# A weight ring that turns to three slots one unit earlier, and steps of VectorE and ScalarE put in another order, in a two-layer hybrid transformer kernel

### What is the reference?

```python
mod_lat = split(silu_c @ w_mod[l] + b_mod[l], 6)      # likewise mod_ctx from c_ctx
a_lat = modulate(x, norm1_g[l], mod_lat[0], mod_lat[1])   # rms_norm(x, g) * (1 + scale) + shift
a_ctx = modulate(h, norm1_g[l], mod_ctx[0], mod_ctx[1])
m_lat, m_ctx = token_mixers(a_lat, a_ctx, w_in[l], w_out[l], ...)  # attention, retention, Fourier
x = x + mod_lat[2] * m_lat
x = x + mod_lat[5] * sq_relu_mlp(modulate(x, norm2_g[l], mod_lat[3], mod_lat[4]), w_ff1[l], w_ff2[l])
if need_ctx:                                          # layer 0 only
    h = h + mod_ctx[2] * m_ctx
    h = h + mod_ctx[5] * sq_relu_mlp(modulate(h, norm2_g[l], mod_ctx[3], mod_ctx[4]), w_ff1[l], w_ff2[l])
def sq_relu_mlp(h, w1, w2): return square(relu(h @ w1)) @ w2
```

### What was edited?

- TAIL0, the first unit of the three-slot ring, moves from uf+64 to uf+63; the order of the slots, the units whose slot they take over and the counts of loads follow from that.
- ScalarE, layer 0: the high part of unit uf+3 is formed after the first hidden tile (relu 0) instead of between steps 5 and 6 of the context norm. Near the end of layer 0 the high parts, the squares for norm 4 and the steps of norm 3 stand in another order.
- VectorE and TensorE, layer 0 output projection: modulation chunk 9 is turned and reduced at tile 5 instead of tile 6, and the late modulation units follow one to a tile.
- VectorE, feed-forward halves with modulation: residual steps 2 and 3 come together, and modulation units 5 and 6 after them.
- TensorE, layer 1, before the feed-forward: it waits for the low part of unit uf+1 before the last keep_clock, which issues 6 matmuls instead of 4.

```diff
--- before.py
+++ after.py
@@ -301,7 +301,7 @@
 
         return S[a_lo_name(j)], 4 * n + j // 2 + 1
 
-    TAIL0 = UP + UO + 64
+    TAIL0 = UP + UO + 63
 
     THIRD = BASE[1] + UP + UO + 2
 
@@ -311,15 +311,15 @@
 
     def slot_of(u):
 
-        return 2 if u == THIRD else (2, 0, 1)[(u - TAIL0) % 3] if in_tail(u) else u % 2
+        return 2 if u == THIRD else (2, 1, 0)[(u - TAIL0) % 3] if in_tail(u) else u % 2
 
     def slot_before(u):
 
         if TAIL0 < u < BASE[1]:
             return u - 3
         if u == THIRD:
-            return BASE[1] - 3
-        return u - (4 if u == THIRD + 2 else 2)
+            return BASE[1] - 1
+        return u - (4 if u in (BASE[1] + 1, THIRD + 2) else 2)
 
     def raw_count(u):
 
@@ -327,7 +327,7 @@
             return (u - TAIL0) // 3 + 1 + ((TAIL0 + 1) // 2, TAIL0 // 2, 0)[slot_of(u)]
         if u == THIRD:
             return (BASE[1] - 1 - TAIL0) // 3 + 2
-        return u // 2 + 1 - ((3 if u > THIRD else 2, 2)[u % 2] if u >= BASE[1] else 0)
+        return u // 2 + 1 - ((3 if u > THIRD else 2, 3)[u % 2] if u >= BASE[1] else 0)
 
     def unit_through(u):
 
@@ -1033,8 +1033,6 @@
                 hi_static(uf + 2)
                 for j in range(KT):
                     norm_hi(2, j)
-                    if j == 5:
-                        hi_static(uf + 3)
             else:
                 for u in range(UO):
                     if u < 7:
@@ -1053,7 +1051,7 @@
                     norm_hi(5, k)
 
             for k in range(4):
-                if l == 0 and k > 1 or k == 3:
+                if l == 0 and k or k == 3:
                     hi_static(uf + k + 2)
                 relu(hid + k, 0, k % 2, k, lin + k + 1, first, LAT if l == 0 and k >= 2 else 0, l == 1 and k < 2)
                 if l and k < 2:
@@ -1062,7 +1060,7 @@
                     hidden_hi(hid, 0, 0, first)
                     hidden_hi(hid + 1, 0, 1, first)
 
-            past = ((0, 0), (3, 2))[l]
+            past = ((0, 0), (3, 3))[l]
 
             def half(c, par):
                 for k in range(8):
@@ -1089,7 +1087,7 @@
                     for m in (2 * k, 2 * k + 1):
                         stat_squares(3, m, S["resid_done"], RES_FF[0] + 56 + m + 1)
                 norm_root(3)
-                for his, ms, ks in (((0, 1), (0, 1), (0, 1)), ((2,), (), (2,)), ((3, 4), (2, 3), ()), ((5,), (), (3, 4)), ((), (4, 5), (5,)), ((6, 7), (6, 7), (6, 7))):
+                for his, ms, ks in (((0, 1), (0, 1), (0, 1)), ((2,), (), (2,)), ((3,), (2, 3), (3, 4)), ((4,), (), ()), ((5,), (4, 5), (5,)), ((6, 7), (6, 7), (6, 7))):
                     for i in his:
                         hi_static(uf + 70 + i)
                     for m in ms:
@@ -1538,14 +1536,12 @@
                         sq_add(1, m - 1)
                     if m < 2:
                         mod_reduce(0, 7 + m, 5 + m)
-                    if m == 6:
+                    if m == 5:
                         mod_reduce(0, 9, 7)
                         dve.wait_ge(S["mod_evac"], 10)
                         gain(0, 1)
-                    if 1 <= m < 5:
+                    if 1 <= m < 7:
                         late(m - 1, macc)
-                    elif m >= 6:
-                        late(m - 2, macc)
 
                 def context(m):
 
@@ -1603,12 +1599,9 @@
                     m(4)
                 elif l == 0:
                     mod_reduce(0, 11, 9)
-                r(2)
+                r(2, 3)
                 if streams:
-                    m(5)
-                r(3)
-                if streams:
-                    m(6)
+                    m(5, 6)
                 r(4, 5)
                 if streams:
                     m(7)
@@ -2086,7 +2079,7 @@
                 if l == 0 and u < 2:
                     pe.wait_ge(S["mod_evac"], 7 + u)
                     mod_sums(S["mod_used"], MID - MOD0 + 4 * u + 3, 20 + 4 * u + 3, matt[:, u])
-                if l == 0 and u == 6:
+                if l == 0 and u == 5:
                     pe.wait_ge(S["mod_evac"], 9)
                     mod_sums(S["mod_used"], LATE - MOD0 + 3, 31, macc)
             if l == 0:
@@ -2104,7 +2097,8 @@
                 stats_last(5)
                 keep_clock(ps7, 2)
                 spread(5)
-                keep_clock(ps7, 4)
+                pe.wait_ge(S["lo_done"], uf + 2)
+                keep_clock(ps7, 6)
 
             n = (1, 5)[l]
             pe.wait_ge(S["lo_done"], uf + (2 if l else 1))
```

### What did one profiled run look like?

One profiled execution on the slowest core, in us unless ns is written; L12 is line 12 of the kernel. 1 busy time (PEld: TensorE's weight loads), 2 busy tenths in 40 slices (PEclk: granted clock), 3 DMA queues, 4 the chain that ended last, 5 costly groups with the idle time before them and its releaser, 6 DMA issues.

```text
span 1641.3 us, 23017 instructions
## 1 busy us (share of the span) xinstructions
PE 1588.8 (97%) x8826; PEld 1357.5 (83%) x8826; DVE 1008.9 (61%) x1442; ACT 590.8 (36%) x958; POOL 653.0 (40%) x355
## 2 busy tenths in 40 slices
PE   6899999999999999999999999999999999999999
PEld 2688988988888888888888888887997788888887
DVE  5778977657775767656566668686544543444442
ACT  4532247652532221212212244334753422223222
POOL 1425688912333322232222454347004444444442
PEclk9899999999999999999999999999999999999999
DMA  9234212014233434354343433231002233323332
GB/s 327 96 128 129 72 40 90 14 56 138 84 98 120 129 104 141 90 154 129 108 145 87 148 105 89 77 97 46 1 1 77 78 90 99 94 89 99 93 98 94
DMA packets 170187, 162.28 MB, mean 99 GB/s; under 512 B 6625, under 2 KB 134257, under 8 KB 170097
## 3 DMA queue, kind: packets, MB, share of 16 engines
q1 hardware_dynamic: 170096, 161.02, 32.2%
HBM read 158.90 MB, written 2.10 MB: 98 GB/s over the span
## 4 chain that ended last, share of the span: by engine, by line
PE 88%; DVE 4%; ACT 3%; POOL 2%; issue 2%; DMA 1%; SPq 0%; DVEq 0%; ACTq 0%; POOLq 0%
PE psA L2045 29%; PE psB L2045 28%; PE ps L2019 4%; PE psS L1665 2%; PE psA L1823 2%; PE psB L1823 2%; PE psA L1824 2%; PE psA L1825 2%; PE psB L1825 2%; PE psB L1824 2%; DVE Ab L1529 2%; PE ps L1665 1%; PE psS L1825 1%; PE psS L1823 1%; PE psS L1824 1%
## 5 line engine op out<-in xcount | busy, mean ns | idle before, releaser
L567 POOL TENSOR_TENSOR Wlo<-raw,Whi 128x1024 fp32r<-128x1024 f32 x156 | 381.5, 2446 | 801.2 <-ACT Whi L733 801.2
L733 ACT ACTIVATE Whi<-raw 128x1024 fp32r<-128x1024 f32 x181 | 191.6, 1059 | 606.1 <-PE psB L2045 289.3
L1529 DVE TENSOR_TENSOR Ab<-Tb 128x512 f32<-128x512 f32 (+2 forms) x68 | 159.6, 2347 | 161.2 <-ACT Tb L1003 161.2
L2045 PE MATMUL psB<-Ahi,Whi 128*128 128x512 f32 (+1 forms) x432 | 136.5, 358 | 2.2 <-POOL Wlo L571 1.1
L1307 DVE SCALAR_TENSOR_TENSOR X<-psB,modT,X 128x256 f32<-128x256 f32 (+1 forms) x104 | 67.1, 665 | 114.6 <-PE psB L2045 114.5
L2045 PE MATMUL psB<-Ahi,Wlo 128*128 128x512 f32 (+1 forms) x432 | 136.6, 358 | 0.0
L2045 PE MATMUL psA<-Ahi,Whi 128*128 128x512 f32 (+1 forms) x424 | 134.0, 359 | 2.6 <-DVE Alo L1185 1.5
L2045 PE MATMUL psB<-Alo,Whi 128*128 128x512 f32 (+1 forms) x432 | 135.8, 357 | 0.0
L2045 PE MATMUL psA<-Ahi,Wlo 128*128 128x512 f32 (+1 forms) x424 | 133.5, 358 | 0.0
L2045 PE MATMUL psA<-Alo,Whi 128*128 128x512 f32 (+1 forms) x424 | 132.7, 356 | 0.0
L2045 PE MATMUL psA<-Hhi,Whi 128*128 128x512 f32 (+1 forms) x368 | 117.2, 361 | 9.9 <-DVE X L1307 9.7
(11 more groups left out here) (351 smaller groups left out, 3558.5 us busy)
## 6 DMA issues: line engine op xcount, KB each, us to landing
raw<-in_w_ff_dram SPq DMA_DIRECT2D x135, 512.0 KB, 4.1
modraw<-in_w_mod_dram SPq DMA_DIRECT2D x72, 512.0 KB, 4.3
raw<-in_w_in_dram SPq DMA_DIRECT2D x36, 512.0 KB, 3.7
modst<-in_w_mod_dram SPq DMA_DIRECT2D x16, 512.0 KB, 5.9
raw<-in_w_out_dram SPq DMA_DIRECT2D x16, 512.0 KB, 4.0
modat<-in_w_mod_dram SPq DMA_DIRECT2D x8, 512.0 KB, 3.8
macc<-in_w_ff_dram SPq DMA_DIRECT2D x5, 512.0 KB, 3.6
Xin<-in_x_dram SPq DMA_DIRECT2D x8, 256.0 KB, 8.0
```

The lines of the kernel that those rows point to most:

```text
L567: nc.gpsimd.tensor_tensor(Wlo[:, s, :], raw[:, s, :], Whi[:, s, :], ALU.subtract).then_inc(S["lo_done"], 1)
L733: nc.scalar.activation(whis[slot], raws[slot], ACT.Copy).then_inc(S["hi_done"], 1)
L1529: V.tensor_tensor(Ab[:, k % 2, c0:c1], Tb[:, k % 2, c0:c1], Tb[:, k % 2, c0:c1], ALU.mult).then_inc(S["h_full"], 1)
L2045: last = mm(dst[:, c0:c1], wt, x[:, i, c0:c1], start=f, stop=e)
```

### How long did it take before?

| | before |
|---|---|
| median of 3 executions | 1643.07 us (1641.02 to 1646.27) |
| profiled execution, its own time | 1643.07 us |
| its span | 1641.3 us |
| TensorE busy (PE) | 1588.8 us, 97% |
| VectorE (DVE) | 1008.9 us, 61% |
| ScalarE (ACT) | 590.8 us, 36% |
| GpSimd (POOL) | 653.0 us, 40% |
| chain that ended last | PE 88%, DVE 4%, ACT 3%, POOL 2%, issue 2%, DMA 1% |

### Did it help?

Slower: a run takes 0.64% more time than it did.

| | before | after |
|---|---|---|
| median of 9 executions each | 1641.07 us (1638.22 to 1646.27) | 1656.35 us (1647.40 to 1664.29) |
| ratio after/before, 95% interval | | 1.0064 (1.0041 to 1.0087) |
| profiled execution, its own time | 1643.07 us | 1646.6 us |
| its span | 1641.3 us | 1644.8 us |
| TensorE busy | 1588.8 us | 1584.4 us |

The change makes the kernel slower by 0.64%, which is 10.5 us of 1641 (6.7 to 14.3 by the interval). The medians of the nine lie 15.3 us apart; the ratio is the figure to use, because it rests on more executions of the changed kernel than the nine. Over 41 of them the time ran from 1643.6 to 1664.3 us, the mean granted clock of TensorE from 0.994 down to 0.983, and the two go together (correlation -0.87); a 42nd, a slow one of 1669.05 us at clock 0.978, is left out.

A forecast was written before the change was run, and what follows sets the result against it. TensorE is busy for 97% of the span and no matmul goes away, so only waits can be won back. Terms +1.6 +0.9 +1.0 +0.1 -1.5 sum to +2.1 us, giving 1645 us, range 1638 to 1650.

The forecast's parts named there:

- The wait at tile 5: Layer 0 output projection: TensorE turns chunk 9 at 386.19 but its accumulation ends at 387.78, a new wait of 1.6 us.
- The high part of uf+3: Behind relu 0 in layer 0: low part ready at about 448.3 instead of 447.41 us, 0.9 us lost.
- Modulation units 5 and 6 back to back: Two halves with both streams: units of 2.73 us each can delay residual 4 or the low part, counted 1 us in all.
- the credit of 1.5 us: End of layer 0: new ScalarE order frees VectorE earlier before the 2.9 us wait, uf+74's high part later; 1.5 us won.
- the earlier third slot wins nothing: Tail of layer 0: ScalarE still makes uf+64's high part after the same hidden step, so the 1.2 us wait stays.
- keep_clock: Layer 1 before the feed-forward: two more matmuls, 2 x 0.23 us by 5.44/24, mostly inside a wait, 0.1 us lost.
- The strongest way to the other side: End of layer 0: waits of 2.9, 1.2 and 1.1 us all won back, new waits absorbed, about 1638 us; faster 0.18.

### Why was the prediction wrong?

It forecast +2.1 us, 1645 us, a range of 1638 to 1650 us and no change beyond 0.3%. The kernel became 0.64% slower (10.5 us; 6.7 to 14.3), with a median of 1656.35 us, above the range. The main cause is two parts of the change: VectorE's moves (modulation chunk 9 turned at tile 5, and modulation units 5 and 6 behind residual 3) and the high part of uf+3 behind relu 0. They make TensorE, which was 97% busy, wait for data that used to be ready. Alone they made the kernel 0.35% (0.16 to 0.54) and 0.31% (0.08 to 0.54) slower, and together 0.47% (0.22 to 0.71); with both put back, the rest of the change ran at 0.9998 of the time before (0.9977 to 1.0020). The moves of VectorE weigh most: against executions of the kernel before with the same mean granted clock they cost 6.0 us (an estimate from all executions), the high part 1.8 us, the whole change 7.6 us.

The steps that failed are four of the five terms of the sum: three waits or delays were priced too low, and a credit was given where no gain was seen. Two mechanisms were not in it: the lower clock behind a wait, and a GpSimd subtraction that holds up VectorE's chain.

- **The wait at tile 5 was right.** The prediction took the end of the accumulation in VectorE against the end of the tile, and said 1.6 us. The changed kernel waited 1.48 us for macc, and was 1.8 us behind kernels without the move after that stretch. With the moves of VectorE alone the wait was 0.9 us, and with the high part of uf+3 added 1.6 us; these two were only 0.2 to 0.4 us behind, as their granted clock stayed at 1.00 in the same stretch where it was 0.83 in the kernels without the move.
- **The high part of uf+3: the wait was right, the clock was left out.** It said +0.9 us, from the order of ScalarE's steps. The wait grew from 1.1 to 2.2 us, but behind it the matmuls started 0.42 us apart instead of 0.23 for some 3 us: TensorE ran at 1.2 GHz. With this part alone the stretch cost 2.8 us, three times the term. The Trainium skill ("TensorE: Matmul & The Clock Gate", section "What's actually happening") has the clock gate set by how busy TensorE has been, with these two levels; the trace agrees in this, since the same place behind a wait of only 1.1 us stayed at a granted clock of 1.00. The length of the wait alone does not tell it: behind the new waits of 1.3 to 1.5 us the granted clock stayed at 1.00, and behind the new one of 1.1 us in layer 1 it did not.
- **Modulation units 5 and 6 back to back: the place was right, the cost too small.** The prediction allowed 0 to 1.5 us for each of two halves and counted 1 us in all. Both came out near the upper bound: 1.33 and 1.5 us, 2.8 in all. Back to back alone would not have done it. Two units at 2.73 us, begun at 564.36 us, and the residual step of 1.13 us behind them would have ended at about 571 us (an estimate from these three durations), and TensorE asked at 571.73 us. But the two units took 7.51 us, because a GpSimd subtraction of 2.47 us fell into them and one VectorE instruction took 2.87 us. That turned 0.8 us to spare into the wait of 1.33 us. A subtraction fell into unit 6 in the kernel before too, at no cost to TensorE, since unit 5 was already done:

```profile
571.49 4.86 DVE L1135 SCALAR_TENSOR_TENSOR macc<-modraw,csil,macc 128x512 f32<-128x512 f32 x4
```

- **The end of layer 0: the credit of 1.5 us was false.** The prediction saw both sides, that VectorE is freed earlier and that the high part of unit uf+74 moves behind two norm steps, and credited the first. The second took it all: the wait of 2.9 us for X became one of 2.1 us for the low part of uf+74 with smaller ones beside it, 4.5 us in place of 3.9 with this part alone. The time with this part alone was 0.9999 (0.9976 to 1.0023), which leaves 4 us either way; at equal clock it was 1.7 us longer (1.0 to 2.4, an estimate). So no gain is seen, and probably a loss of 1 to 2 us. The step that the earlier third slot wins nothing, because ScalarE's order holds the high part back, was right: TensorE waited 1.9 us for the low parts of uf+63 and uf+64 before, and 2.4 us with this part alone.
- **keep_clock: 0.1 us was forecast, 1.0 us measured in the trace.** The two matmuls were priced at the full clock and hidden in a wait. But the new wait stands before the keep_clock, TensorE idled 1.1 us and the clock fell; all 6 matmuls ran at half pace (2.92 us for 1.4) and ended after the first tile could have begun. With this part alone the time was 1.0004 (0.9986 to 1.0023), so it is seen in the trace and is too small for the times to show.

Put together, the terms are 1.8, 2.8 and 2.8 us, 0 to 1.7 us for the end of layer 0, and 1.0 us: 8.4 to 10.1 us in place of 2.1, within the interval of the measured loss. The agreement is not to be pressed, as some of these are waits and others the lateness after a stretch, and the first would be 0.2 to 0.4 us by the other two kernels. The strongest way to the other side that the prediction named, all of the waits at the end of layer 0 won back, did not occur: of the 5.2 us named there, none came back.

What is left open is how the rest of the measured loss divides. Two things in the traces are large enough, the pace of 4.16 or 4.24 us for the same matmuls and stretches of lower clock that fall at different places in different executions. The clock accounts for about 1.5 us: the mean granted clock was 0.9895 over 41 executions of the changed kernel and 0.9906 over 58 of the kernel before, at 1.4 us for each 0.001. Why it was lower is shown only in part: two stretches at the lower clock, behind the waits for uf+3 and in layer 1, belong to the change; the others differ from execution to execution.

### What carries over to other kernels?

Where one engine is busy 97% of the time, reordering the others can hardly win and easily lose: compare, for each moved step, the time at which its result will be ready with the time at which the busy engine asks for it, and count the difference in full. Price a longer wait of TensorE also with the matmuls behind it at the lower clock, here 1.7 us on top of a wait that grew from 1.1 to 2.2 us (waits of 1.3 to 1.5 us elsewhere cost none), and put no wait in front of matmuls whose only task is to keep the clock. A chain of VectorE steps with two inputs in SBUF that is made longer has less room for the GpSimd work that falls into it, here 2.05 us, and the step queued behind it pays.

### What did the runs show that was not expected?

- The pace of the same matmuls at full granted clock has two values, 4.16 and 4.24 us for 24 (half of 512 and half of 256 columns), each kept over several tiles in a row, from 9 to over 140 us. In the profiled execution of the kernel before, 692 to 755 us went at 4.16 and 760 to 785 us at 4.24. The kernel with only the moves of VectorE ran at 4.24 from 693 to 916 us; the kernel with both parts did so too, from 704 us on. The change without both parts and the kernel with only the later high part of uf+3 showed the pattern of the kernel before, and the whole change a third one, so the pattern seems to follow the program more than the execution. The cause is open. Over the 370 us of the halves 2% are 7 us, more than the measured effect of one part.
- Granted clock is also lost far from any wait of the change: in the kernel with both parts it was 0.63 and 0.51 between 230 and 250 us, which put it some 8 us behind before it reached anything that had been changed. TensorE was busy 9.19 and 10.00 of 10 us there. The kernel with only the new ring and order, and the change without both costly parts, had 0.51 and 0.52 between 1134 and 1148 us in the same way, TensorE being busy throughout.

```profile
230.00:240.00 10.00, 9.19 (x54) 8.55 (x54) 7.76 (x12) 3.02 (x5) 7.89 (x7) 0.63 0.01 2
240.00:250.00 10.00, 10.00 (x52) 9.22 (x53) 4.26 (x8) 2.17 (x5) 4.67 (x7) 0.51 0.00 1
```

These are the stages of the kernel with both parts in the columns used above, the granted clock third from the end. Single executions therefore differ by more than the effect that was to be explained, while the same low part in two traces, compared stretch by stretch, repeats to 0.1 us where neither lost clock.
